# Causal mask for eleven attention heads copied into PSUM by ScalarE, first weights and memory tokens in one array, ten blank products

**Trace summary.** How to read it: one execution, slowest core, us unless ns; L and a number is a source line. 1 busy time by engine, 2 the same in 40 slices (tenths; PEclk the granted TensorE clock), 3 DMA queues, 4 the chain that set the end, 5 groups by cost and what they waited for, 6 DMA issues and landing times.

```text
span 2124.5 us, 39402 instructions
## 1 busy us (share of the span) xinstructions
PE 2105.9 (99%) x14412; PEld 1932.3 (91%) x14412; DVE 1403.1 (66%) x2505; ACT 1151.5 (54%) x2105; POOL 2.2 (0%) x11
## 2 busy tenths in 40 slices
PE   9999999999999999999999999999999999999997
PEld 8999899999999998888887888899999999988886
DVE  5667677777676775455756558677776676755556
ACT  5655556555565554445555556465555555644442
POOL 0000000000000000000000000000000000000000
PEclk9999999999999999999999999999999999999999
DMA  9654646565555555555454454646565555465552
GB/s 341 233 172 162 221 156 236 198 201 187 206 181 197 196 189 180 186 207 187 171 183 166 155 179 148 219 159 208 192 212 190 196 181 205 167 237 218 190 190 95
DMA packets 203968, 408.77 MB, mean 192 GB/s; under 512 B 7792, under 2 KB 9584, under 8 KB 203120
## 3 DMA queue, kind: packets, MB, share of 16 engines
q1 hardware_dynamic: 203888, 407.71, 55.0%
HBM read 404.53 MB, written 3.15 MB: 192 GB/s over the span
## 4 chain that ended last, share of the span: by engine, by line
PE 97%; DVE 2%; ACT 1%; issue 0%; DMA 0%; DVEq 0%; SPq 0%; ACTq 0%
PE acc L1411 31%; PE acc L1413 31%; PE acc L1412 31%; PE acc L1521 0%; PE acc L1695 0%; PE acc L1527 0%; DVE w_lo L826 0%; PE acc L1669 0%; PE acc L1575 0%; PE acc L1593 0%; PE acc L1699 0%; PE acc L1738 0%; DVE x_tok L1380 0%; DVE x_tok L1384 0%; PE acc L1707 0%
## 5 line engine op out<-in xcount | busy, mean ns | idle before, releaser
L826 DVE TENSOR_TENSOR w_lo<-raw,w_hi 128x512 fp32r<-128x512 f32 x1460 | 965.8, 687 | 572.0 <-ACT w_hi L476 568.9
L476 ACT ACTIVATE w_hi<-raw 128x512 fp32r<-128x512 f32 x1452 | 883.5, 629 | 698.3 <-PE acc L1413 691.0
L1411 PE MATMUL acc<-ffn_xT,w_hi 128*128 128x256 f32 x3016 | 835.3, 277 | 0.0
L1412 PE MATMUL acc<-ffn_xT,w_hi 128*128 128x256 f32 x3016 | 832.7, 276 | 0.0
L1413 PE MATMUL acc<-ffn_xT,w_lo 128*128 128x256 f32 x3016 | 832.7, 276 | 0.0
L1412 PEld LDWEIGHTS acc<-ffn_xT,w_hi 128*128 128x128 f32 x3016 | 566.3, 188 | 0.2
L1411 PEld LDWEIGHTS acc<-ffn_xT,w_hi 128*128 128x128 f32 x3016 | 566.1, 188 | 0.2
L1413 PEld LDWEIGHTS acc<-ffn_xT,w_lo 128*128 128x128 f32 x3016 | 566.1, 188 | 0.0
L1412 PE MATMUL acc<-w_lo,ffn_act 128*128 128x512 f32 (+1 forms) x699 | 271.3, 388 | 0.0
L1413 PE MATMUL acc<-w_hi,ffn_act 128*128 128x512 f32 (+1 forms) x699 | 271.3, 388 | 0.0
L1411 PE MATMUL acc<-w_hi,ffn_act 128*128 128x512 f32 (+1 forms) x699 | 271.3, 388 | 0.0
(11 more groups left out here) (253 smaller groups left out, 1197.5 us busy)
## 6 DMA issues: line engine op xcount, KB each, us to landing
raw<-in_ffn_w_up SPq DMA_DIRECT2D x176, 1024.0 KB, 4.9
raw<-in_ffn_w_down SPq DMA_DIRECT2D x88, 1024.0 KB, 5.1
raw<-in_diff_w_in SPq DMA_DIRECT2D x40, 1024.0 KB, 5.1
raw<-in_w_out SPq DMA_DIRECT2D x32, 1024.0 KB, 5.1
raw<-in_pool_w_in SPq DMA_DIRECT2D x16, 1024.0 KB, 5.3
raw<-in_mem_w_kv SPq DMA_DIRECT2D x14, 1024.0 KB, 11.0
gb<-in_ln_g SPq DMA_DIRECT2D x12, 256.0 KB, 5.3
gb<-in_ln_b SPq DMA_DIRECT2D x12, 256.0 KB, 7.2
```

The source lines that it names most:

```text
L476: nc.scalar.activation(hi, raw[:, k % SLOTS, j * CHUNK:j * CHUNK + st.width], ACT.Copy).then_inc(hi_made, 1)
L826: nc.vector.tensor_tensor(lo, raw[:, k % SLOTS, j * CHUNK:j * CHUNK + st.width], hi.bitcast(F32), ALU.subtract).then_inc(lo_made, 1)
L1411: pe.matmul(out, w[0], x[0], start=start, stop=False, skip_group_check=True)
L1412: pe.matmul(out, w[0], x[1], start=False, stop=False, skip_group_check=True)
```

**Starting point.**

| what | value |
|---|---|
| median of 3 runs | 2127.03 us (2126.65 to 2127.71) |
| the profiled execution | 2126.26 us, span 2124.5 us |
| TensorE products busy | 2105.9 us (99%) |
| TensorE weight loads busy | 1932.3 us (91%) |
| VectorE busy | 1403.1 us (66%) |
| ScalarE busy | 1151.5 us (54%) |
| chain that ended last | PE 97%, DVE 2%, ACT 1% |
| a 256-column product (L1411), mean | 277 ns |
| mask products (L1699) | 48 tensor rows, 1122.0 to 1278.6 us |
| blank products (L1598) | 16 tensor rows, 1.06 to 4.84 us |
| TensorE waits listed from 0 to 40 us | 1.1 us for the blank data, 1.0 us for the first low part |
| DMA rate, 5 to 10 us; 10 to 12 us | 197 to 348 GB/s in the single microseconds; 408 GB/s |
| granted clock of TensorE, 0 to 40 us | 1.00 in every stretch |

**Reference program.**

```python
# memory: its keys of layer 0 are the first product of the kernel
kv = mem @ w_kv
k = kv[..., :MEM_WIDTH].reshape(B, MEM_LEN, MEM_HEADS, MEM_HEAD_DIM)
...
# differential attention of layer 1, one block of 128 queries
s = jnp.einsum('bqhcd,bkhcd->bhcqk', q_blk, k).astype(jnp.float32) * scale
causal = key_pos[None, :] <= q_pos[:, None]
s = jnp.where(causal, s, -jnp.inf)
p = jax.nn.softmax(s, axis=-1)
a = p[:, :, 0] - lam * p[:, :, 1]
return jnp.einsum('bhqk,bkhd->bqhd', a.astype(v.dtype), v)
```

**Patch.** Three things change. First, for heads 1 to 11 the four mask products are gone: when the exponentials of a head are done, ScalarE copies a tile (mask, zeros, mask; 128 x 384, read twice) into both score banks, and the next head's score products add onto it; they wait for this copy instead of the exponentials. Head 0 keeps its mask products. Second, the host lays the first 512 columns of the memory weights and the transposed memory tokens side by side, 768 columns for each block of 128 rows; seven transfers bring both, in place of seventeen, into memory of their own, so the stream's first chunk uses no slots. Third, ten blank products run at the start in place of eight.

```diff
-MEM_PARTS = ((0, 1), (1, 2), (2, 4), (4, 6), (6, 8), (8, 12), (12, 16))
-SINGLES = 2 * PIECE
+FIRST_PARTS = ((0, 1), (1, 2), (2, 4), (4, 6), (6, 8), (8, 12), (12, 16))
...
-        return (c * self.uses[s] + (self.loads[s] + k // SLOTS + 1) - (1 if s < SINGLES // PIECE else 0)) * 16
+        return (c * self.uses[s] + self.loads[s] + k // SLOTS) * 16
...
+    first, = region("head", [("first", [P, KT, CHUNK + S], F32)])
...
-    mask = sb("mask", [P, P])
+    mask = sb("mask", [P, 3, P])
...
+    def from_first(st, c):
+
+        return st is s_kv and c == 0
+
+    def raw_place(st, c, k, j):
+
+        if from_first(st, c):
+            return first[:, PIECE * k + j, 0:CHUNK]
+        return raw[:, k % SLOTS, j * CHUNK:j * CHUNK + st.width]
...
-            if not (isinstance(free, int) and free <= 0):
+            if not (isinstance(free, int) and free <= 0) and not (st is s_kv and c == 1):
...
-        def load_mem(i):
-            lo, hi = MEM_PARTS[i]
-            sp.dma_start(mem_raw[:, lo:hi, :], a["mem_T"][:, lo:hi, :]).then_inc(mem_loaded[i], 16)
-
-        def load_single(i):
-            j = i % PIECE
-            sp.dma_start(raw[:, i // PIECE, j * CHUNK:(j + 1) * CHUNK], a["mem_w_kv"][0][i * P:(i + 1) * P, 0:CHUNK]).then_inc(
-                granule_loaded[i], 16)
-
-        for i in range(SINGLES):
-            if i in (0, 1, 2, 4, 6):
-                load_mem((0, 1, 2, 4, 6).index(i))
-            load_single(i)
-        for k in range(2, 4):
-            load_mem(3 + k)
-            load_piece(s_kv, 0, k, a["mem_w_kv"][0], 0)
+        for (lo, hi), loaded in zip(FIRST_PARTS, first_loaded):
+            sp.dma_start(first[:, lo:hi, :], a["first"][:, lo:hi, :]).then_inc(loaded, 16)
...
-        nc.gpsimd.affine_select(out=mask[:, :], in_=mask[:, :], compare_op=ALU.is_ge, fill=MASKED,
-                                base=0, pattern=[[-1, P]], channel_multiplier=1).then_inc(ident_made, 1)
+        for t in (0, 2):
+            ins = nc.gpsimd.affine_select(out=mask[:, t, :], in_=mask[:, t, :], compare_op=ALU.is_ge, fill=MASKED,
+                                          base=0, pattern=[[-1, P]], channel_multiplier=1)
+        ins.then_inc(ident_made, 1)
...
-            nc.scalar.activation(memT[:, lo:hi, 0, :], mem_raw[:, lo:hi, :], ACT.Copy).then_inc(hi_split["mem"], 1)
+            nc.scalar.activation(memT[:, lo:hi, 0, :], first[:, lo:hi, CHUNK:CHUNK + S], ACT.Copy).then_inc(hi_split["mem"], 1)
...
-                if i < SINGLES:
-
-                    act_e.wait_ge(granule_loaded[i], 16)
-                    nc.scalar.activation(w_hi[:, s_kv.split_at(k, j), :], raw[:, k, j * CHUNK:(j + 1) * CHUNK], ACT.Copy).then_inc(hi_made, 1)
-                else:
-                    hi_granule(s_kv, c, k, j)
+                hi_granule(s_kv, c, k, j)
...
+                def mask_next(h):
+
+                    act_e.wait_ge(exped, h + 1)
+                    both = mask[:, :, :].rearrange("p (a t) n -> p a (t n)", a=1).broadcast_to([P, 2, 3 * P])
+                    nc.scalar.activation(acc[:, 4:6, 0:3 * P], both, ACT.Copy).then_inc(masked, 1)
+
...
                         if (n, j) == (SCORE_SLOT[h] + 1, 0):
                             head_exp(h)
+                        if (n, j) == (SCORE_SLOT[h] + 1, 1) and h < HEADS - 1:
+                            mask_next(h)
...
-        for _ in range(8):
+        for _ in range(10):
             pe.matmul(acc[:, 7, 0:P], conv[:, 0, 0, 0:P], conv[:, 0, 0, 0:P], start=True, stop=True)
...
                             if h > 0:
-                                pe.wait_ge(exped, h)
+                                pe.wait_ge(masked, h)
                             for m in range(2):
                                 mp = slice(m * QK, (m + 1) * QK)
                                 for t in range(TT):
-                                    pe.matmul(acc[:, 4 + m, t * P:t * P + (t + 1) * P], qkT[mp, h, t * P:(t + 1) * P],
-                                              qkT[mp, h, S:S + (t + 1) * P], start=t == 0, stop=False, skip_group_check=True)
-                            for m in range(2):
-                                for t in range(TT):
-                                    ins = pe.matmul(acc[:, 4 + m, 2 * t * P:(2 * t + 1) * P], ident_r[:, :], mask_r[:, :],
-                                                    start=False, stop=True, skip_group_check=True)
+                                    ins = pe.matmul(acc[:, 4 + m, t * P:t * P + (t + 1) * P], qkT[mp, h, t * P:(t + 1) * P],
+                                                    qkT[mp, h, S:S + (t + 1) * P], start=h == t == 0, stop=h > 0, skip_group_check=True)
+                            if h == 0:
+                                for m in range(2):
+                                    for t in range(TT):
+                                        ins = pe.matmul(acc[:, 4 + m, 2 * t * P:(2 * t + 1) * P], ident_r[:, :], mask_r[:, :],
+                                                        start=False, stop=True, skip_group_check=True)
                             ins.then_inc(scored, 1)
...
-    for name in ("x", "mem"):
-        laid_out[f"{name}_T"] = np.asarray(inputs[name])[0].reshape(S, KT, P).transpose(2, 1, 0)
+    x_T, mem_T = (np.asarray(inputs[name])[0].reshape(S, KT, P).transpose(2, 1, 0) for name in ("x", "mem"))
+    first_keys = np.asarray(inputs["mem_w_kv"])[0, :, 0:CHUNK].reshape(KT, P, CHUNK).transpose(1, 0, 2)
+    laid_out.update(x_T=x_T, first=np.concatenate([first_keys, mem_T], axis=2))
```

More of the change, by code:

```diff
@@ L199, in build @@
     _, x_rows = region("tokens", [margin, split_x])
-    _, _, kvbuf, qmT0, _, memT, mem_raw, x_raw = region("memory", [
+    _, _, kvbuf, qmT0, _, memT, _, x_raw = region("memory", [
         split_x, margin, ("kv", [P, 8, 512], F32), ("qmT", [P, MEM_HEADS, S], F32), ("moving_margin", [P, MOVING_MARGIN], F32), ("memT", [P, KT, 2, S], F32R),
-        ("mem", [P, KT, S], F32), ("x", [P, KT, S], F32)])
+        ("between", [P, KT, S], F32), ("x", [P, KT, S], F32)])
+    first, = region("head", [("first", [P, KT, CHUNK + S], F32)])
     _, _, _, _, _, dT, pool_h, pool_a, pool_b, probs0, _, pool_hi2, pool_lo2 = region("pool", [
@@ L217, in build @@
         ("rest", [P, 2 * S - APART], F32)] + held_split)
-    _, _, _, kv_hi2, kv_lo2 = region("kv_head", [split_x, margin, apart] + pair_split)
+    _, _, _, _, _, _, _, kv_hi2, kv_lo2 = region("kv_head", [
+        split_x, margin, ("kv", [P, 8, 512], F32), ("qmT", [P, MEM_HEADS, S], F32), ("moving_margin", [P, MOVING_MARGIN], F32),
+        ("memT", [P, KT, 2, S], F32R), ("apart", [P, POOL_APART], F32)] + pair_split)
     _, _, diff_hi, diff_lo = region("diff_head", [split_x, margin] + held_split)
@@ L296, in build @@
     s_out, s_up, s_down = (s_out0, s_out1), (s_up0, s_up1), (s_down0, s_down1)
-    granule_loaded = [sem(f"granule_loaded{i}") for i in range(SINGLES)]
     piece_loaded = [sem(f"piece_loaded{s}") for s in range(SLOTS)]
@@ L302, in build @@
     granule_used = sem("granule_used")
-    mem_loaded = [sem(f"mem_loaded{i}") for i in range(len(MEM_PARTS))]
+    first_loaded = [sem(f"first_loaded{i}") for i in range(len(FIRST_PARTS))]
     x_loaded, x_tok_loaded = [sem(f"x_loaded{i}") for i in range(4)], sem("x_tok_loaded")
@@ L346, in build @@
     rotated, qk_banked, qk_copied = sem("rotated"), sem("qk_banked"), sem("qk_copied")
-    scored, shifted, exped, mixed = sem("scored"), sem("shifted"), sem("exped"), sem("mixed")
+    scored, shifted, exped, mixed, masked = sem("scored"), sem("shifted"), sem("exped"), sem("mixed"), sem("masked")
     att_T, att_copied, o_made, squared = sem("att_T"), sem("att_copied"), sem("o_made"), sem("squared")
@@ L449, in _ @@
         nc.gpsimd.memset(ident[:, :], 0.0).then_inc(zeroed, 1)
-        nc.gpsimd.memset(mask[:, :], 0.0).then_inc(zeroed, 1)
+        nc.gpsimd.memset(mask[:, :, :], 0.0).then_inc(zeroed, 1)
         pool.wait_ge(zeroed, 2)
@@ L465, in hi_granule @@
         def hi_granule(st, c, k, j):
-            if j == 0:
+            if j == 0 and not from_first(st, c):
                 act_e.wait_ge(piece_loaded[k % SLOTS], st.loaded(c, k))
@@ L475, in hi_granule @@
                 act_e.wait_ge(granule_used, free)
-            nc.scalar.activation(hi, raw[:, k % SLOTS, j * CHUNK:j * CHUNK + st.width],
-                                 ACT.Copy).then_inc(hi_made, 1)
+            nc.scalar.activation(hi, raw_place(st, c, k, j), ACT.Copy).then_inc(hi_made, 1)
         def hi_piece(st, c, k):
@@ L590, in mem_hi @@
         def mem_hi(lo, hi):
-            for part, loaded in zip(MEM_PARTS, mem_loaded):
+            for part, loaded in zip(FIRST_PARTS, first_loaded):
                 if part[0] == lo:
                     act_e.wait_ge(loaded, 16)
-            nc.scalar.activation(memT[:, lo:hi, 0, :], mem_raw[:, lo:hi, :], ACT.Copy).then_inc(hi_split["mem"], 1)
+            nc.scalar.activation(memT[:, lo:hi, 0, :], first[:, lo:hi, CHUNK:CHUNK + S], ACT.Copy).then_inc(hi_split["mem"], 1)
```

(8 more changed lines are left out.)

**Predicted.** TensorE was taken to bound the kernel, its products busy for 99% of the span and 97% of the chain. 2127.0 - 5.5 (masks) - 0.7 (start) = 2120.8 us, range 2118.5 to 2123.0.

**After the run.** Run time stayed within half a per cent, down by 0.29%.

| what | before | after |
|---|---|---|
| median | 2127.30 us (9 runs, 2126.65 to 2127.74) | 2120.89 us (9 runs, 2120.53 to 2121.91) |
| profiled execution | 2126.26 us, span 2124.5 us | 2121.23 us, span 2119.5 us |

The changed kernel is 6.4 us faster: ratio 0.9971, 95% interval 0.9963 to 0.9980, that is 4.3 to 7.9 us. The profiled pair differs by only 5.0 us, since before's profiled execution lies 1.0 us under its median and after's 0.3 us over its own. So the traces say where time went to a few hundredths of a microsecond, and the medians say how much to one or two.

The account below looks back on a forecast made before the run.

Parts of the forecast that it names:

- the mask term: Heads 1 to 11, scores: dropping four mask products saves 0.50 us a head, 5.5 us for eleven heads.
- the start term: Start of the kernel: two more blanks and fewer, joined transfers save TensorE time, booked at 0.7 us.
- What the copy costs: Between a head's exponentials and the next scores: ScalarE's mask copy, bounded by 1.02 us, charged 0 to 0.5 us in all.
- a second of room: Before the next head's scores: copy ends by 1258.9 us, scores start at 1259.86 us, the tightest pair seen.
- two more blanks would fill the gap of 0.95 us: Before the first product: two more blanks of 0.47 us each fill TensorE's 0.95 us wait for the first low part.
- the slow stretch would end earlier: First products, 0.41 us each until 9.14 us against 0.28 us after: if slowness ends earlier, up to 1.6 us come back.
- the weights of granule 8: First chunk: ScalarE waited for these until 17.01 us, capping the start's gain at what fewer transfers save, some 1 us.
- The strongest case against: ScalarE copies late, score groups wait 0.7 us; first transfers land 1 us later: 2130 us. Chances: 0.02 slower, 0.12 within 0.2%.

**Why the prediction came true, and which terms were off.**

The total was forecast at 2120.8 us and measured at 2120.89 us. That closeness is partly luck: the mask term, 5.5 us, was 1.0 to 1.3 us too large (4.5 us in the traces, 4.2 us by the medians), and the start term, 0.7 us, was 0.8 us or more too small (1.5 to 2.2 us by the medians). The two errors cancelled.

**The main cause.** The four mask products of eleven heads took TensorE time, and TensorE bounds the kernel. With the mask part alone the kernel took 2122.68 us against 2126.87 us, 4.2 us of the 6.4 us. With four products of the same shape put back for each of these heads, behind the signal that the scores are done, it took 2125.50 us against 2127.33 us. The stretch from the first score product to the last transposes of the mixed scores took 165.9 us there, against 161.3 us in the changed kernel and 165.8 us before. So it is TensorE's time. It is not a shorter chain to the exponentials: in two heads of that variant the exponentials started as early behind the scores as in the changed kernel (2.04 against 2.05 us), and the next scores still came 6.98 us later, as before the change. The kernel before also had no wait there to shorten, since the last exponential ended 2.2 us or more ahead of the next head's scores.

**Each head's share.** The prediction read 0.50 us from the distance of the first mask product to the next granule, times eleven, 5.5 us. Measured: 0.45 us a head, within 0.44 to 0.47 us in all eleven. The first product behind the scores now costs 0.33 us to the next one, where the first behind the masks cost 0.28 us; so part of what stood in the group's span moved to the product that comes next. The term should have been read from the score products to the second product after the group, not from the group itself.

**What the copy costs.** The prediction bounded the copy at 1.02 us, put its end a microsecond ahead of the scores, and charged 0 to 0.5 us. The copy took 0.82 us and ended 1.55 us ahead at the same head of the changed kernel. The prediction called the pair that it read the tightest it saw, with "a second of room", by which a microsecond is meant. It was not the tightest there is: in two heads the copy ended 0.62 to 0.64 us ahead. That still held, and no wait for the copy is listed. With no copy at all the heads took 161.4 us against 161.3 us, so its cost there is nil. The 0.5 us was still lost, by another way that the prediction didn't name: at one place TensorE's transposes wait for a ScalarE copy that hangs, 6.54 us behind the scores, on a run of VectorE and then ScalarE work with no gaps. What TensorE saves in front of it turns into waiting there (0.48 us before, 0.92 us after). That makes 11 x 0.45 - 0.45 = 4.5 us, which is what the stretch with the heads shows.

That the next scores can add onto a tile that ScalarE wrote is what the Trainium skill states, "PSUM — Partial Sum Buffer", section "The four PSUM rules": writes of VectorE and ScalarE leave the accumulation bits alone, and a later product without the starting flag accumulates where an earlier product has set the bit. The changed kernel leans on this: head 0 still starts both banks with products, and the later heads use no starting flag. No row of a trace shows the bits, and no run here tried columns that no product had written.

**The start.** The prediction booked 0.7 us. With the start part alone the kernel was 1.5 us faster (interval 3.4 us faster to 0.6 us slower), the changed kernel with four products put back for each of the eleven heads was 1.8 us faster (3.6 us faster to 0.6 us slower), and the changed kernel's trace is 1.0 us ahead when ScalarE first copies finished banks out. Three steps of the prediction can be judged:

- That two more blanks would fill the gap of 0.95 us ahead of the first product: they ran until 5.70 us, but the first product came at 6.19 us, later than before's 5.80 us. The joined transfer lands both operands at once, ScalarE rounds the tokens first and then the weights, and TensorE waits for the second. The prediction had no term for this.
- That the slow stretch would end earlier: products took 0.28 us from 6.53 us on, where before they took 0.41 us until 9.14 us. The granted clock reads 1.00 in all these stretches, so the level has to be read from durations; a start-to-start distance of 0.21 us against 0.11 us fits 1.2 against 2.4 GHz. But with the joined array and only eight blanks the products were fast from 6.08 us on too, after 1.19 us without work; there the pace had risen at the end of the blanks, which took 3.63 us in place of 3.78 us. So the traces do not show that the ten blanks did it, and with one execution of each variant the share of the blanks stays open.
- That the weights of granule 8, the ninth block, cap the gain at about 1 us: the cap is real, and it was not the only one. With ten blanks and the old transfers TensorE ran 0.8 us ahead, lost 0.6 us of that waiting for the third block, which the prediction had not named, and then waited 0.8 us for the ninth. The joined array lifted the cap by more than was booked: in its five executions the ninth block was being rounded at 14.93 to 15.83 us, and in the three with separate transfers at 17.01 to 17.86 us.

The rate of the transfers from 5 to 10 us went up; first the kernel before, then the changed one (window, its length, granted clock, share of the DMA engines, GB/s):

```profile
5.00:10.00 5.00, 1.00 0.93 299
```

```profile
5.00:10.00 5.00, 1.00 1.06 441
```

Before, the first eight blocks came in transfers of 128 and 256 KB; after, in transfers of 384 and 768 KB. The Trainium skill, "DMA: Bandwidth & Descriptors", section "Bandwidth", says to batch transfers to 1 MiB or more for three quarters of the peak or better; its table is of transfers issued from GpSimd, and these were issued from SP. The direction agrees: 299 against 441 GB/s. No run here split the size of a transfer from the layout of its rows, or from their issue: before, the transfer with the ninth block was issued at 8.07 us, and after, all seven had been issued by 4.19 us. Which of these did it isn't shown.

**How well the start can be known.** Five executions with the joined array had their first copy of finished banks at 28.78, 28.81, 29.10, 29.12 and 30.02 us, and three with the separate transfers at 29.83, 30.84 and 30.94 us. The means, 29.2 and 30.5 us, differ by 1.4 us, near the 1.5 to 2.2 us of the medians. But executions of the same start differ by up to 1.2 us among themselves, and one with the joined array was no faster than the kernel before, so a term of 0.7 us can't be confirmed from one pair of traces.

**The strongest case against** was ScalarE reaching the copy late, with every score group waiting 0.7 us, and the first transfers landing 1 us later. The scores waited for no copy: the trace of the changed kernel lists no such wait. The first product did come 0.39 us later, and that was made up within the first block of weights.

**What to carry to other kernels.**

Where one engine bounds a kernel at 99%, count the instructions that another engine can do in its idle time, and read what they cost over a distance that takes in the neighbour behind them; the group's own length was 10% too much here. Where the saved time lies in front of a wait on a third engine, look for a fixed distance (6.54 us here): it gives that saving back once. And at the start, feed first and warm up second: in the one execution with extra blank products and the old transfers nothing was gained, since TensorE then waited for the third and the ninth block of weights.

**What was not expected of the hardware.**

The pace of TensorE's first products differs between executions and doesn't follow the count of blanks alone. With eight blanks and separate transfers, products were fast from 9.34 us and 9.85 us; both executions had about 1 us without work behind slow blanks. With ten blanks they were fast from 6.92 us (separate transfers) and from 6.53 us and 6.80 us (joined). In three executions, all with the joined array, the pace rose while the blanks still ran: from about 4.0 us and 4.9 us (ten blanks; the distance from one row to the next fell from 0.21 us to 0.11 us), and at the last blank, at about 4.4 us (eight blanks). These three then kept the fast pace over 0.60 to 1.19 us without work. Blanks that began at 1.06 us in every execution thus went with a fast pace from anywhere between 4.0 and 9.85 us. All five executions with ten blanks were fast by 6.92 us and only one of three with eight was, which is too few to say what the two more do.

In the profiled execution of the changed kernel most products of 256 columns are 118 ns apart for some 20 us behind the first layer norm of layer 1 (1390 to 1407 us), where those of the kernel before are 113 ns apart. The kernel with the four products behind the signal shows the same; the kernel before and the other five, with the same code there, don't. From the last transposes of the heads to the end of the span the changed kernel takes 838.0 us and the kernel before 837.5 us; these 0.5 us are part of why the profiled pair differs by less than the medians. Stretches at 116 to 118 ns stand at other places in every trace, in the kernel before for instance from 300 to 320 us. The cause is open.
